# A decoder layer with sparse experts: pooling split round two scalings, and expert 0's weights loaded in the mixer's tail

**Profile.** The page is one execution under the profiler, slowest core; times in us unless marked ns, Lnnn a source line. Parts: engine busy times, 40 slices in busy tenths (PEclk is TensorE's granted clock), DMA queues, the critical chain, the costliest instruction groups (busy, mean ns, idle before and its releaser), DMA issues.

```text
span 2222.2 us, 34778 instructions
## 1 busy us (share of the span) xinstructions
PE 2105.7 (95%) x12281; PEld 1626.4 (73%) x12282; DVE 1507.1 (68%) x1565; ACT 1239.7 (56%) x1418; POOL 601.9 (27%) x586
## 2 busy tenths in 40 slices
PE   7989999989999769999999999999999999999993
PEld 5757888856888647777777777777777777777772
DVE  5554337456334648887767877677889877878873
ACT  4374235348223246776555665565777766767754
POOL 2260000326100323232222222222333343233231
PEclk9989999989999779999999999999999999999997
DMA  8202326320333189999888988888999998999975
GB/s 265 79 17 68 99 93 230 93 56 16 100 97 128 69 297 358 373 371 316 272 291 281 321 315 287 269 318 298 343 374 373 365 315 300 334 318 352 372 260 175
DMA packets 222069, 536.50 MB, mean 241 GB/s; under 512 B 19689, under 2 KB 100746, under 8 KB 221946
## 3 DMA queue, kind: packets, MB, share of 16 engines
q1 hardware_dynamic: 195514, 481.57, 60.3%
q0 software_dynamic: 24784, 52.25, 9.2%
q10 hardware_dynamic: 1712, 1.90, 0.4%
HBM read 495.43 MB, written 38.92 MB: 240 GB/s over the span
## 4 chain that ended last, share of the span: by engine, by line
PE 54%; issue 3%; DVE 3%; ACT 2%; DMA 2%; SPq 0%; ACTq 0%; DVEq 0%; POOLq 0%
PE banks L1730 28%; PE banks L1735 14%; PE banks L1748 7%; PE banks L1713 2%; DVE w_lo_e L1601 2%; ACT w_hi_e L1463 2%; PE banks L1741 1%; PE banks L1718 1%; PE banks L1753 1%; DVE a_lo L1612 1%; DVE raw_e L1698 0%; DMA raw_e<-in_w_up 0%; DMA x_rows<-y,entries 0%; DMA x_rows<-glu,entries 0%; DMA x_rows<-y_s,entries 0%
## 5 line engine op out<-in xcount | busy, mean ns | idle before, releaser
L1601 DVE TENSOR_TENSOR w_lo_e<-raw_e,w_hi_e 128x2048 fp32r<-128x2048 f32 x384 | 872.3, 2289 | 237.2 <-ACT w_hi_e L1463 237.0
L1463 ACT ACTIVATE w_hi_e<-raw_e 128x2048 fp32r<-128x2048 f32 x384 | 727.5, 1911 | 120.6 <-PE banks L1735 89.5
L1730 PE MATMUL banks<-w_hi_e,x_hi 128*128 128x512 f32 x1024 | 334.3, 408 | 2.8 <-ACT w_hi_e L1463 2.3
L1730 PE MATMUL banks<-w_hi_e,x_lo 128*128 128x512 f32 x1024 | 322.8, 396 | 0.0
L1735 PE MATMUL banks<-w_lo_e,x_hi 128*128 128x512 f32 x1024 | 282.1, 397 | 1.3
L491 DVE TENSOR_TENSOR w_lo_m<-raw_m,w_hi_m 128x2048 fp32r<-128x2048 f32 (+2 forms) x54 | 113.6, 2103 | 205.1 <-ACT w_hi_m L481 205.0
L1735 PEld LDWEIGHTS banks<-w_lo_e,x_hi 128*128 128x128 f32 x1024 | 192.3, 189 | 51.9 <-DVE w_lo_e L1601 8.3
L1730 PEld LDWEIGHTS banks<-w_hi_e,x_lo 128*128 128x128 f32 x1024 | 194.1, 190 | 45.4
L1730 PEld LDWEIGHTS banks<-w_hi_e,x_hi 128*128 128x128 f32 x1024 | 184.5, 190 | 49.7 <-ACT w_hi_e L1463 8.3
L764 PE MATMUL banks<-h_hi,w_hi_m 128*128 128x512 f32 x496 | 196.5, 396 | 5.6 <-DVE h_lo L1210 2.9
L765 PE MATMUL banks<-h_lo,w_hi_m 128*128 128x512 f32 x496 | 193.2, 390 | 0.0
(11 more groups left out here) (279 smaller groups left out, 3107.1 us busy)
## 6 DMA issues: line engine op xcount, KB each, us to landing
raw_e<-in_w_up SPq DMA_DIRECT2D x256, 1024.0 KB, 10.7
raw_e<-in_w_down SPq DMA_DIRECT2D x128, 1024.0 KB, 9.1
raw_m<-in_w_in SPq DMA_DIRECT2D x40, 512.0 KB, 5.3
raw_m<-in_w_in SPq DMA_DIRECT2D x10, 1024.0 KB, 7.2
raw_m<-in_w_attn_br SPq DMA_DIRECT2D x16, 512.0 KB, 4.0
raw_m<-in_w_out SPq DMA_DIRECT2D x8, 1024.0 KB, 5.0
xs<-in_x SPq DMA_DIRECT2D x12, 512.0 KB, 5.9
raw_m<-in_w_pool_br SPq DMA_DIRECT2D x16, 256.0 KB, 4.5
```

Source lines behind the costliest of these rows:

```text
L1463: nc.scalar.activation(w_hi[:, h, :], raw[:, r, :], ACT.Copy).then_inc(hi_done, 1)
L1601: nc.vector.tensor_tensor(w_lo[:, h, :], raw[:, r, :], w_hi[:, h, :].bitcast(F32), ALU.subtract).then_inc(lo_done, 1)
L1730: nc.tensor.matmul(ps[:, bank + c, :], m[:, 2 * s + i, :], whi[:, i, 512 * c:512 * c + 512], start=s == 0 and i == 0 and which == 0, stop= ...
```

**Old kernel.**

| what | value |
|---|---|
| time, median of 3 | 2224.76 us |
| profiled execution, its own time | 2223.91 us |
| its span in the trace | 2222.2 us |
| PE busy | 2105.7 us (95%) |
| DVE busy | 1507.1 us (68%) |
| ACT busy | 1239.7 us (56%) |
| POOL busy | 601.9 us (27%) |
| mean granted TensorE clock | 0.975 |
| memory traffic | 240 GB/s over the span |

**Reference program.**

```python
h = rmsnorm(x, norm1_g)
proj = h @ w_in + b_in                      # q | k | v | u | g_attn | g_pool
q, k = partial_rope(q), partial_rope(k)
y_attn = sliding_window_gqa(q, k, v, sinks) @ w_attn_br     # window 128, 16 heads, 2 kv heads
y_pool = multiscale_causal_pool(u) @ w_pool_br              # mean of last 2, 4, 8, 16 tokens minus u, per group
x = x + (sigmoid(g_attn) * y_attn + sigmoid(g_pool) * y_pool) @ w_out
h2 = rmsnorm(x, norm2_g)
gates, idx = softmax(top_k(h2 @ w_router + b_router, 4))
x = x + sum over chosen e: gate * (swiglu(h2 @ w_up[e] + b_up[e]) @ w_down[e] + b_down[e])
out = rmsnorm(x, normf_g)
```

**Patch.** On POOL, the pooling of group 3 is cut into its window sums (four passes) and the rest (scale, fix, subtract, keep the history). The sums now stand between the scalings of units 0 and 1, the rest between those of 1 and 2. ACT writes the high part of the first gate slot, and moves the pairs of q7, with the last early tile; DVE writes the low part of that slot one unit earlier, and takes the reciprocal of unit 1 ahead of the mask of unit 2.

The first 8 of the experts' 12 raw slots are laid over the mixer's h and w split buffers, which are placed first for that. SyncE loads expert 0's up weights into them inside the mixer, when the last output projection is done. The item table's store and reload move from SyncE to ACT, and the wait for the stores of x2 moves from the mixer's end to the start of the expert block, ahead of the bias rows. In the expert block ACT and DVE split the first three slots ahead of the token parts, and POOL fetches the first slot lists from constant rows instead of rows read from the item table.

```diff
+        with nc.sbuf_tensor("raw_e", [P, ITEM_SLOTS, SLOT], F32) as raw:
+            pass
...
+    h_hi, h_lo = sb("h_hi", [P, KT, HALF], F32R), sb("h_lo", [P, KT, HALF], F32R)
+    w_hi, w_lo = sb("w_hi_m", [P, SPLIT, SLOT], F32R), sb("w_lo_m", [P, SPLIT, SLOT], F32R)
...
 mixer, SyncE
-        sp.wait_ge(items_done, 1)
-        sp.dma_start(item_dram[0:E, :], first_i[0:E, :]).then_inc(items_stored, 16)
...
+        sp.wait_ge(out_ready, 4 * TT)
+        for part in range(2):
+            for c in range(PH_SLOTS):
+                r = PH_SLOTS * part + c
+                sp.dma_start(keep["raw"][:, r, :].rearrange("p (k n) -> p k n", n=DFF),
+                             w_up_first.rearrange("(k p) n -> p k n", p=P)[:, 2 * c:2 * c + 2, DFF * part:DFF * part + DFF]).then_inc(keep["raw_loaded"][r], 16)
         for t in range(SEQ // P):
             sp.wait_ge(biased, t + 1)
             sp.dma_start(x2_dram[P * t:P * t + P, :], x2_tiles[t]).then_inc(x2_final, 16)
-        sp.wait_ge(items_loaded, 16)
-        sp.wait_ge(x2_final, 16 * SEQ // P)
 mixer, ACT
-                if ti == slot_last[s] and s + 2 < GATE0:
+                if ti == slot_last[s] and s + 2 <= GATE0:
                     hi_part(act, hf, s + 2)
...
-                    if unit:
-                        hi_part(act, hf, GATE0)
-                if ti - 1 in ROPED:
+                if ti - 1 in ROPED and ti < EARLY:
                     move_pairs(hf, ROPED.index(ti - 1))
+                if ti == EARLY - 1:
+                    move_pairs(hf, ROPED.index(ti))
...
+        act.wait_ge(items_done, 1)
+        act.dma_start(item_dram[0:E, :], first_i[0:E, :]).then_inc(items_stored, 16)
...
+        act.wait_ge(items_loaded, 16)
 mixer, POOL
-            pooling((0, 1, 2))
+            for g in range(3):
+                pooled_from(g, window_sum(g))
+            keep_history(0, 3)
             for m in range(UNITS):
-                if m == 2:
+                if m == 1:
                     pool.wait_ge(proj_evac, hf * NPE + U3_AT + 1)
-                    pooling((3,))
+                    sums = window_sum(3)
+                elif m == 2:
+                    pooled_from(3, sums)
+                    keep_history(3, 4)
                 pair = probs[:, m % 4, :, 0:2 * P]
 mixer, DVE
                     mask_unit(hf, unit)
                     if unit:
-                        invert(hf, unit - 1)
+                        invert(hf, 0)
+                    else:
+                        lo_part(dve, hf, GATE0)
                     for g in range(2 * unit, 2 + unit):
                         mixed_lo(hf, g)
-                    if unit:
-                        lo_part(dve, hf, GATE0)
+                if ti == NPE - 1:
+                    invert(hf, 1)
...
-                if n <= UNITS:
+                if 3 <= n <= UNITS:
                     invert(hf, n - 1)
 experts, SyncE
+        sp.wait_ge(x2_final, 16 * TILES_C)
         for half in range(2):
             sp.dma_start(b_raw[E * half:E * half + E, :], b_up).then_inc(b_loaded, 16)
...
-        e = expert_of(sp, 0)
-        load(e, w_up, 0, G_RAW)
-        load(e, w_up, DFF, L_RAW)
 experts, ACT
-        for s in range(2):
+        for s in range(RING):
             hi(0, 0, G_RAW + s, s, s, fresh=True)
         for b in range(2):
             x_part(0, b, (T_BANK, L_BANK)[b])
-        hi(0, 0, G_RAW + 2, 2, 2, fresh=True)
 experts, DVE
-        dve.wait_ge(b_loaded, 32)
...
-        lo(0, G_RAW, 0, 0)
+        for s in range(RING):
+            lo(0, G_RAW + s, s, s)
+            if s == 0:
+                raise_biases()
         for b in range(2):
             x_part(0, b, (T_BANK, L_BANK)[b])
-        for s in range(1, RING):
-            lo(0, G_RAW + s, s, s)
 experts, POOL
-        b0 = start_of(0)
-        fetch_main(b0, 1)
+        fetch_main(0, 1)
         pool.wait_ge(fetched, 16)
         gather_main(1)
-        fetch_side(b0, 1)
+        fetch_side(0, 1)
...
         for g in range(2, 4):
-            fetch(g - 1, g)
+            fetch_main((g - 1) * SLOTS_PER_EXPERT, g)
+            fetch_side((g - 1) * SLOTS_PER_EXPERT, g)
```

More of the change, by code:

```diff
@@ L175, in decoder_layer @@
         }
+        keep["raw_loaded"] = [whole.enter_context(nc.semaphore(f"raw_loaded_e{r}")) for r in range(ITEM_SLOTS)]
+        keep["x2_final"] = whole.enter_context(nc.semaphore("x2_final"))
+        with nc.sbuf_tensor("raw_e", [P, ITEM_SLOTS, SLOT], F32) as raw:
+            pass
+        keep["raw"] = raw
         with ExitStack() as scope:
@@ L178, in decoder_layer @@
                   pool_scale, w_pool, w_o, norm2_g, w_router[0], b_router, c_ident, c_before,
-                  c_masks, c_freq, c_fix, x2_dram, h2_dram, slot_dram, item_dram, b_down[0])
-        raw = sb("raw_e", [P, ITEM_SLOTS, SLOT])
+                  c_masks, c_freq, c_fix, x2_dram, h2_dram, slot_dram, item_dram, b_down[0], w_up[0])
+        sb("raw_place", [P, ITEM_SLOTS, SLOT])
         with ExitStack() as scope:
@@ L186, in mixer @@
           pool_scale, w_pool, w_o, norm2_g, w_router, b_router, c_ident, c_before, c_masks,
-          c_freq, c_fix, x2_dram, h2_dram, slot_dram, item_dram, b_down):
+          c_freq, c_fix, x2_dram, h2_dram, slot_dram, item_dram, b_down, w_up_first):
     def sb(name, shape, dt=F32):
@@ L196, in mixer, with shared @@
     item_row, n_items = keep["item_row"], keep["n_items"]
+    def shared(name, shape, second_name, second_shape):
+        with nc.sbuf_tensor(name, shape, F32) as first:
+            pass
+        return first, sb(second_name, second_shape, F32R)
+    h_hi, h_lo = sb("h_hi", [P, KT, HALF], F32R), sb("h_lo", [P, KT, HALF], F32R)
+    w_hi, w_lo = sb("w_hi_m", [P, SPLIT, SLOT], F32R), sb("w_lo_m", [P, SPLIT, SLOT], F32R)
+    xs, q_hi = shared("xs", [P, TT, D], "q_hi", [P, KT, HALF])
+    rows = sb("rows", [P, TT, D])
     before = sb("before", [P, P])
@@ L209, in mixer @@
     cos, sin = sb("cos", [P, HALF]), sb("sin", [P, HALF])
[L211 to L215, removed]
     g1_row, bd = shared("g1_row", [P, D], "bd_stack", [P, D])
     g2_row, g_stack = shared("g2_row", [P, D], "g_stack", [P, D])
-    xs, q_hi = shared("xs", [P, TT, D], "q_hi", [P, KT, HALF])
-    rows = sb("rows", [P, TT, D])
-    h_hi, h_lo = sb("h_hi", [P, KT, HALF], F32R), sb("h_lo", [P, KT, HALF], F32R)
     q, q_lo = shared("q", [P, KT, HALF], "q_lo", [P, KT, HALF])
@@ L229, in mixer @@
     raw = sb("raw_m", [P, RAW, SLOT])
-    w_hi, w_lo = sb("w_hi_m", [P, SPLIT, SLOT], F32R), sb("w_lo_m", [P, SPLIT, SLOT], F32R)
     h2 = q[:].rearrange("p k n -> p (k n)").rearrange("p (t n) -> p t n", n=D)
@@ L306, in mixer @@
     GB_BANK, LOGIT_BANK, RANK_BANK, GT_BANK, STACK = (0, 2), (5, 4, 6), (7, 7, 6), 5, 3 * E
-    gb_ready, biased, x2_final = sem("gb_ready"), sem("biased"), sem("x2_final")
+    gb_ready, biased, x2_final = sem("gb_ready"), sem("biased"), keep["x2_final"]
     bd_raw = raw[0:STACK, 0, 0:D]
@@ L439, in _ @@
             sp.dma_start(rows[:, t, :], x2_dram[P * t:P * t + P, :]).then_inc(x2_back, 16)
-        sp.wait_ge(items_done, 1)
-        sp.dma_start(item_dram[0:E, :], first_i[0:E, :]).then_inc(items_stored, 16)
-        sp.dma_start(item_dram[E:ITEM_ROW, :], extra_i[0:ITEM_ROW - E, :]).then_inc(items_stored, 16)
-        sp.wait_ge(items_stored, 32)
-        sp.dma_start(item_row[:], item_dram.rearrange("(a i) c -> a (i c)", a=1)).then_inc(items_loaded, 16)
+        sp.wait_ge(out_ready, 4 * TT)
[4 more added lines that the diff above has]
+                             w_up_first.rearrange("(k p) n -> p k n", p=P)[:, 2 * c:2 * c + 2, DFF * part:DFF * part + DFF]).then_inc(keep["raw_loaded"][r], 16)
         for t in range(SEQ // P):
@@ L694, in _ @@
         gates_turned(1)
+        act.wait_ge(items_done, 1)
+        act.dma_start(item_dram[0:E, :], first_i[0:E, :]).then_inc(items_stored, 16)
+        act.dma_start(item_dram[E:ITEM_ROW, :], extra_i[0:ITEM_ROW - E, :]).then_inc(items_stored, 16)
+        act.wait_ge(items_stored, 32)
+        act.dma_start(item_row[:], item_dram.rearrange("(a i) c -> a (i c)", a=1)).then_inc(items_loaded, 16)
+        act.wait_ge(items_loaded, 16)
     @block.tensor
@@ L1000, in _ @@
                     pool.wait_ge(x2_stored[t], 16)
[L1002 to L1017, removed]
@@ L1019, in _, with window_sum, pooled_from @@
-            pooling((0, 1, 2))
+            def window_sum(g):
+                w = POOL_WINDOWS[g]
+                src, n, i = u[:, g, :], 1, 0
+                while n < w:
+                    lo = 2 * n - 1
+                    st.link(nc.gpsimd.tensor_tensor(win[i % 2][:, lo:], src[:, lo:], src[:, lo - n:HIST + HALF - n], ALU.add))
+                    src, n, i = win[i % 2], 2 * n, i + 1
+                return src
+            def pooled_from(g, src):
+                st.link(nc.gpsimd.tensor_scalar(pooled[:, g, :], src[:, HIST:], 1.0 / POOL_WINDOWS[g], None, ALU.mult))
+                st.link(nc.gpsimd.tensor_tensor(pooled[:, g, 0:HIST], pooled[:, g, 0:HIST],
```

(23 more changed lines are left out.)

**Effect.** Run time stayed within half a per cent, down by 0.41%.

The changed kernel takes 2215.48 us (median of 6 runs, 2213.97 to 2217.36), the kernel before took 2224.86 us beside it; the ratio is 0.9959, with a 95% interval from 0.9948 to 0.9969. It is 9.4 us faster, where 28 were forecast.

The account below looks back on a forecast made before the run. The prediction held that order, not throughput, bounds the kernel where the change acts. It summed 19 us at the attention starts and 9 at the boundary to 28, from 2224.8 to about 2197 us, range 2188 to 2208.

Parts of the forecast that it names:

- 9 round the block boundary: Last scatter to first expert product: early weights and moved store wait bring that product from 801.70 to about 792.5, 9 us.
- the term of 19 us: Both attention starts: 7.08 us ACT idle, some 2 of delayed start and part of the slow clock; about 9.5 per half.
- unit 0 is scaled early: Attention start: window sums begin once unit 0 is scaled, under the projection of v; part of the 19 us.
- POOL's passes are free beside DVE: Attention start: with the sums moved, about 3.3 of 8.1 us stay between scalings 1 and 2, ACT nearly without wait.
- the slow clock would go with the hole: Attention starts: TensorE falls to 1.2 GHz around the hole; part of the slow clock is taken back, within 9.5 per half.
- the boundary at 779: Mixer's end: with the store wait moved behind the boundary, the expert block starts near 779 us instead of 785.39.
- the tokens were forecast 10 us after the boundary: Expert start: tokens some 10 us after the boundary; DVE's three splits and bias rows hold the first product until about 792.5.
- The two terms: Attention starts, 19 us, and block boundary to first expert product, 9 us: 28 us in all.
- the hole of 7.08 us in ACT closes: First attention start: ACT's 7.08 us idle before its evacuation at 123.41 is taken back.
- the expert loop keeps its pace: Expert loop after the first product: pace unchanged, no gain or loss forecast.
- The strongest way to a slower kernel: Mixer's tail: 8 MB early weights crowd it, boundary later than 785, clock low in both attention starts; about 2231 us.

Follow-up runs that it names:

- The boundary part alone: Changed kernel with all places of the attention part as before; early weights, moved waits and new expert-start order kept: 2224.94 us beside 2226.14, ratio 0.9993.

**Why the prediction was wrong: the sums were moved into work that they slow, and the boundary had a second holder.**

The direction was right and the size was not: 2224.86 us became 2215.48, 9.4 us less, and 28 were forecast, 19 at the two attention starts and 9 round the block boundary.

**The main cause of what was measured is the attention part.** The boundary part alone took 2224.94 us beside 2226.14 (ratio 0.9993, 0.9984 to 1.0002), and both together have a ratio of 0.9959 (0.9948 to 0.9969): the attention part brings some 7.6 us. (A unit is one of 16 steps of attention in each half: score, mask on DVE, exponential on ACT, scaling on POOL, transpose and product on TensorE.) The trace agrees: the stretch from the first attention unit to the split of q is 83.35 us instead of 85.63 in the first half and 81.07 instead of 85.66 in the second, 6.9 together. It comes of POOL's window sums no longer standing between the scalings of units 1 and 2: ACT's idle of 7.08 us there is gone, and so is TensorE's wait of 5.41 us for POOL's scaling. In its place TensorE waits 4.72 us for the mask of unit 2, which is why so little of the hole came back as time. With the first gate slot (the first piece of the gates' weights) split at its old place, and in another run with q7 moved at its old place, the ratio was 0.9959 both times, so the gain is put down to what these two left in: the new places of the sums and of the reciprocals. Those were not run by themselves.

**The first failed step is the term of 19 us.** It measured 6.9 in the traces, 7.6 by the times. The prediction had the window sums of group 3 run under the projection of v, at no cost, and ACT with nearly no wait after it. ACT's long wait went from behind the mask of unit 2 to ahead of it: before unit 1's exponential it stood 5.85 us instead of 2.88 (5.09 instead of 3.52 in the second half). The term took three things for granted.

- *That unit 0 is scaled early.* Before, it was scaled at 103.3 us, in the changed kernel at 109.5, when the projection of v is all but done; 1.5 us of this is the later start of the stretch, 4.7 the change. The gate slot's early split delays the moves of q6's pairs (the operands of its rotary rotation), and its early low part releases 1 MB of weights that travel beside them; the pairs were waited for until 106.35 us (100.16 before), and the rotation, the mask and the reciprocal behind them came late. With the gate slot put back, unit 0 was scaled at 103.3 again and the first attention stretch was 2.9 us shorter, but the second was not, and the kernel took 2216.30 us, no less. The two ratios leave room for some 3 us either way, so the delay is real, and what it costs the whole kernel is not settled.
- *That POOL's passes are free beside DVE.* They are not: DVE's rotation of q7 took 4.5 us beside the sums and 2.1 without them, and the mask of unit 2 stands behind it. With the gate slot back the sums slowed another piece of DVE instead: three passes took 5.5 us instead of 3.5, the slot's split 3.0 instead of 2.3. With the sums left out the two attention stretches shrank by 6.5 us together. That is over half of the 11 to 12 us that are missing from this term. It is not all: even without the sums the two stretches are only 13.4 us shorter than before (80.18 and 77.71 against 85.63 and 85.66), so 5.6 of the 19 us would have been missing with sums that cost nothing. The masks read PSUM and kept their 0.48 us beside POOL. This agrees with the Trainium skill: "SBUF — State Buffer", section "SBUF: two separate sides", has VectorE and GpSimd share one pair of SBUF ports, held for a whole instruction, where a VectorE operation has two SBUF inputs and a GpSimd operation reads SBUF. The traces agree, with 1.34 to 1.64 us for pieces of 0.69, and none for masks.
- *That the slow clock would go with the hole.* In the kernel before it did not come with it: the product with v at 114.56 us already took 1.13 us, where it takes 0.66 at 2.4 GHz, and the granted clock was 0.50 from 115 to 120 us, while TensorE's wait of 5.41 us began only at 116.8. Before the clock fell it had waited 1.44 us for DVE's masks and 1.22 for DVE's copy of v. In the changed kernel TensorE waited 4.7 us for the mask of unit 2, and its matmuls were at the 1.2 GHz level, a transpose group at 1.1 us instead of 0.66, from 117.5 to about 125.8 us. With the sums left out it waited 2.26 and 1.21 us, and they were slow from 116.7 to 123.0 all the same. No run here kept the clock high, so what it costs by itself stays open. Nor is it shown what holds the units once the sums are out: with the rest of group 3 moved ahead of the scaling of unit 1 as well, the kernel took 2205.74 us, no less than the 2204.19 with the sums left out alone, but there the rest of group 3 lengthened a piece of the rotation from 0.69 to 1.64 us.

**The second failed step is the boundary at 779.** The prediction had it follow the last scatter at about 4 us once SyncE no longer waits for the stores. It followed it by 11.1 us, where it was 10.3: POOL's own drain of 4.24 us begins when the scatters have landed and had ended at 785.0 before the change, 0.1 us ahead of the wait that was taken away. The chain showed only the later of two that tied. And that drain began 6.6 us after the last scatter instead of 5.7, most likely because 8 MB of weights were under way ahead of the stores; no run left the early weights out. With the wait put back, SyncE was through 0.7 us behind POOL in its one run, so the move is worth about that. From the boundary to the first expert product it was 13.3 us, where the forecast has 13.5 and the kernel before had 16.3. That the size came out is in part luck: the tokens were forecast 10 us after the boundary, with DVE's three splits holding the product 3.5 us longer. They came after 11.3 us, and the splits ended at 793.9, before DVE could take up the tokens' low part at 794.3, so the tokens held the product. Of the 9 us the trace shows 3.3, and the run of this part alone 1.6 by its ratio, which is not told apart from nothing.

**The two terms do not make the whole.** The traces are 7.2 us apart: 6.9 and 3.3 gained, and 3.0 lost where nothing was forecast. Of these, 1.5 lie ahead of the first attention unit, where the granted clock between 30 and 40 us was 0.83 instead of 1.00, and 0.9 between the first half's attention and the second's, for no reason that a run shows.

**What held:** the direction; the hole of 7.08 us in ACT closes; and the expert loop keeps its pace (1406.5 and 1407.1 us). The strongest way to a slower kernel was that the early weights crowd the tail; the tail did grow, by 0.8 us between the last scatter and the boundary, and by 1.5 us with the boundary part alone.

**What to carry to other kernels.**

Before work of POOL is moved into a gap, list what DVE does in the new place: passes with two SBUF inputs on both engines lengthen each other, and where DVE's next step is on the path, the hole only moves. Where a block boundary is held by one wait, look at when every other engine is through before pricing its removal: the next one may end 0.1 us earlier. And when one idle disappears, ask which wait is next in line for the same unit, here the mask behind the rotation, and price the move by that one.

**What the runs showed of the hardware that was not expected.**

- POOL's drain at the block boundary took 4.24 us in all eight traces, and began only when its indirect scatters had landed, for which POOL waits first; ACT's took 0.01 to 0.6 and DVE's and TensorE's 1.3 us.
- The moves of 16 KB that rotary pairs need were waited for until 1.4 us after their last issue had ended on nearly idle DMA engines (busy share 0.11), and until 4.9 us after it with 1 MB of weights under way.
- Between 30 and 40 us the granted clock was 1.00 in some executions and 0.83 in others, for kernels that do the same there; the first attention unit began at 93.8 us in the first case and at 95.3 to 95.9 in the second.
- A change of values reaches the time: with group 3 pooled otherwise the router chose otherwise, the side products fell from 1920 to 1792, and the stretch from expert 0's first bias product to the end from 1407.1 to 1398.4 us.
